# Third block: rates, keys and values by tokens in one stage, a decay spread for two heads at once, and the last norm's spread two tiles later

### What is the reference?

```python
def second_block(x, ...):
    ...                                  # its last step: x = rmsnorm_2(x, norm_f_g)

def third_block(x, meta_tokens, ...):
    h = jnp.concatenate([meta, x], axis=1)
    h = h + hybrid_mixer(rms_norm(h, norm_mix_w[layer]), w_in[layer], ...)
    h = h + conv_ffn_3(rms_norm(h, norm_ffn_w[layer]), ...)
    return rms_norm(h, norm_final_w)[:, N_META:]

def hybrid_mixer(h, w_in, ...):
    proj = h @ w_in
    fox_qkv, fox_f, gdn_qkv, gdn_z, gdn_b, gdn_a, gates = split_cols_3(proj, IN_SPLITS)
    o_fox = forgetting_attention(...)
    gdn_qkv = jax.nn.silu(causal_dwconv(gdn_qkv, gdn_conv_w))
    beta = jax.nn.sigmoid(gdn_b)
    g = -jnp.exp(gdn_a_log) * jax.nn.softplus(gdn_a + gdn_dt_bias)
    o_gdn = gated_delta_rule(q, k, v, beta, g)
    ...

def gated_delta_rule(q, k, v, beta, g):       # 8 heads of 64
    q = l2_norm(q) * (dk ** -0.5)
    k = l2_norm(k)
    ...                                       # split into chunks
    gc = jnp.cumsum(g, axis=-1)
    decay = jnp.exp(jnp.where(tril, gc[..., :, None] - gc[..., None, :], NEG_INF))
    ...
    q_dec = q * jnp.exp(gc)[..., None]                      # q0 in the kernel
    k_tail = k * jnp.exp(gc[..., -1:] - gc)[..., None]      # rates by tokens: tok
    chunk_decay = jnp.exp(gc[..., -1])                      # last_decay
    ...
```

### What was edited?

In `mix_in_3_stage` the spread of the last norm is issued on PE after tile 10 in place of tile 8, its copy on ACT with tile 11 in place of 9, and the closing step of the factor on DVE with tile 15 in place of 14. `gdn_rates_stage` takes in the transposes of keys and values (values first), so that `token_tiles_stage` is no longer called for them; the decay is spread for the two heads of a tile by one matmul with a matrix `pair`, which ACT writes at the start of the stage, and DVE multiplies 128 rows at once (8 operations for 16). The first three copies of rates become one, two warming matmuls go away, and the transposes use PSUM banks 4 to 7 while the spreads turn over banks 2 and 3.

```diff
--- before.py
+++ after.py
@@ -3096,7 +3096,7 @@
                     cols.product(pe, i, beside=beside)
                     if i == SUMS:
                         last_norm.sums(pe)
-                    if i == SUMS + 2:
+                    if i == SUMS + 4:
                         last_norm.spreads(pe)
                     if TURN <= i < TURN + 4:
                         turns(i - TURN)
@@ -3133,7 +3133,7 @@
                     if i in (SUMS + 2, SUMS + 4):
                         first = 2 * (i - SUMS - 2)
                         last_norm.gain(act, range(first, first + 4))
-                    if i == SUMS + 3:
+                    if i == SUMS + 5:
                         last_norm.keep(act)
                     if 0 <= i - 2 < 12:
                         silu(i - 2)
@@ -3210,7 +3210,7 @@
                         rates.sums(dve, link)
                     if i == SUMS + 1:
                         last_norm.invert(dve)
-                    if i == FV + 1:
+                    if i == FV + 2:
                         last_norm.leave_factor(dve, link)
                     if i == FV:
                         nc.vector.memset(fv[HD:P], 0.0).then_inc(padded, 1)
@@ -3295,31 +3295,57 @@
                 nc.gpsimd.tensor_tensor(yg, yg, z, ALU.mult)
 
 
-def gdn_rates_stage(K, heads, q, q0, tok, last_decay, zeroed):
+def gdn_rates_stage(K, heads, q, q0, tok, last_decay, k_wide, zeroed, keys, values):
 
 
     nc = K.nc
+    k_tok = k_wide[0:C3]
+    lots = [(src[:, t, :], to[:, c:c + n, t * P:(t + 1) * P], c, n, to is k_tok)
+            for src, to in ((values[0], values[1]), (keys, k_tok)) for t in range(4) for c, n in ((0, 4), (4, NC3 - 4))]
+    SPREADS, FIRST = 2 * QUAD, 4
     with ExitStack() as local:
-        turned, turned_out, spread, chain, exped, q_filled, q_out, last_in = (K.sem(n) for n in ("rates_turned", "rates_out", "rates_spread", "rates_chain", "rates_exped", "q_filled", "q_out", "last_in"))
+        turned, turned_out, spread, chain, q_filled, q_out, last_in, picked, cleared, tiles_turned, tiles_out = (K.sem(n) for n in (
+            "rates_turned", "rates_out", "rates_spread", "rates_chain", "q_filled", "q_out", "last_in", "pair_picked", "k_tok_cleared", "tok_turned", "tok_out"))
         last_sum = K.buf(local, "last_sum", [8, NC3])
+        pair = K.buf(local, "pair_pick", [8, QUAD, P])
+
+        def rate(n):
+            return K.ps[0:C3, 0, n * NC3 * 8:(n + 1) * NC3 * 8]
+
+        def tile(n):
+            return K.ps[0:C3, 4 + n % 4, :]
+
         with K.stage() as block:
             @block.tensor
             def _(pe):
+                def turn(n):
+                    src, _, c, count, _ = lots[n]
+                    if n >= 4:
+                        pe.wait_ge(tiles_out, n - 3)
+                    for i in range(count):
+                        last = nc.tensor.transpose(tile(n)[:, i * P:(i + 1) * P], src[:, (c + i) * C3:(c + i + 1) * C3], K.ident)
+                    last.then_inc(tiles_turned, 1)
+
                 for n, row in enumerate((1, 2, 3)):
                     for c in range(NC3):
-                        last = nc.tensor.transpose(K.ps[0:C3, n, c * 8:(c + 1) * 8], heads[:, row, c * C3:(c + 1) * C3], K.ident[0:8, 0:8])
+                        last = nc.tensor.transpose(rate(n)[:, c * 8:(c + 1) * 8], heads[:, row, c * C3:(c + 1) * C3], K.ident[0:8, 0:8])
                 last.then_inc(turned, 1)
-                warm(K, 7, 2)
+                for n in range(FIRST):
+                    turn(n)
                 pe.wait_ge(last_in, 1)
                 for h in range(GDN_HEADS):
-                    last = nc.tensor.matmul(K.ps[:, 3, h * NC3:(h + 1) * NC3], K.pick(h, P), last_sum[:], start=True, stop=True)
+                    last = nc.tensor.matmul(K.ps[:, 1, h * NC3:(h + 1) * NC3], K.pick(h, P), last_sum[:], start=True, stop=True)
                 last.then_inc(spread, 1)
-                for h in range(GDN_HEADS):
-                    for c, (lo, hi) in enumerate(HALVES):
-                        n = 2 * h + c
-                        if n >= 4:
-                            pe.wait_ge(q_out, n - 3)
-                        nc.tensor.matmul(K.ps[:, 4 + n % 4, 0:hi - lo], K.pick(h, P), heads[:, 3, lo:hi], start=True, stop=True).then_inc(q_filled, 1)
+                pe.wait_ge(picked, 1)
+                at = FIRST
+                for n in range(SPREADS):
+                    i, (lo, hi) = n // 2, HALVES[n % 2]
+                    if n >= 2:
+                        pe.wait_ge(q_out, n - 1)
+                    nc.tensor.matmul(K.ps[:, 2 + n % 2, 0:hi - lo], pair[:, i, :], heads[:, 3, lo:hi], start=True, stop=True).then_inc(q_filled, 1)
+                    for _ in range(2 if n % 2 else 1):
+                        turn(at)
+                        at += 1
 
             @block.vector
             def _(dve):
@@ -3327,31 +3353,40 @@
                 nc.vector.tensor_copy(last_sum[:], heads[:, 2, :].rearrange("h (c i) -> h c i", i=C3)[:, :, C3 - 1]).then_inc(last_in, 1)
                 dve.wait_ge(turned, 1)
                 flat = tok[:].rearrange("p n c h -> p n (c h)")
-                for n in range(3):
-                    link(nc.vector.tensor_copy(flat[:, n, :], K.ps[0:C3, n, 0:NC3 * 8]))
+                link(nc.vector.tensor_copy(flat[:, 0:3, :], K.ps[0:C3, 0, 0:3 * NC3 * 8].rearrange("p (n x) -> p n x", n=3)))
                 link(nc.vector.tensor_tensor(flat[:, 2, :], flat[:, 2, :], flat[:, 0, :], ALU.mult))
                 dve.wait_ge(spread, 1)
-                sums = K.ps[0:C3, 3, 0:NC3 * 8].rearrange("p (h c) -> p c h", c=NC3)
+                sums = K.ps[0:C3, 1, 0:NC3 * 8].rearrange("p (h c) -> p c h", c=NC3)
                 nc.vector.tensor_tensor(tok[:, 3], sums, tok[:, 1], ALU.subtract).then_inc(turned_out, 1)
-                for h in range(GDN_HEADS):
-                    rows = slice((h % 2) * HD, (h % 2 + 1) * HD)
-                    for c, (lo, hi) in enumerate(HALVES):
-                        n = 2 * h + c
-                        dve.wait_ge(q_filled, n + 1)
-                        nc.vector.tensor_tensor(q0[rows, h // 2, lo:hi], K.ps[rows, 4 + n % 4, 0:hi - lo], q[rows, h // 2, lo:hi], ALU.mult).then_inc(q_out, 1)
+                for n in range(SPREADS):
+                    i, (lo, hi) = n // 2, HALVES[n % 2]
+                    dve.wait_ge(q_filled, n + 1)
+                    nc.vector.tensor_tensor(q0[:, i, lo:hi], K.ps[:, 2 + n % 2, 0:hi - lo], q[:, i, lo:hi], ALU.mult).then_inc(q_out, 1)
 
             @block.scalar
             def _(act):
+                heads_of = pair[:].rearrange("p i (o x) -> p (i o) x", x=HD)
+                nc.scalar.activation(heads_of, K.ident[0:8, 0:8].unsqueeze(2).to_broadcast((8, 8, HD)), ACT.Copy).then_inc(picked, 1)
+
+                def take(n):
+                    _, to, _, count, key = lots[n]
+                    act.wait_ge(tiles_turned, n + 1)
+                    if key:
+                        act.wait_ge(cleared, 1)
+                    nc.scalar.activation(to, tile(n)[:, 0:count * P].rearrange("p (i c) -> p i c", c=P), ACT.Copy).then_inc(tiles_out, 1)
+
+                for n in range(len(lots)):
+                    take(n)
                 act.wait_ge(turned_out, 1)
                 nc.scalar.activation(tok[:, 3], tok[:, 3], ACT.Exp)
                 for o in range(2):
                     rows = slice(o * HD, (o + 1) * HD)
-                    src = K.ps[rows, 3, 0:NC3 * 8].rearrange("p (i o c) -> p i o c", o=2, c=NC3)[:, :, o, :]
+                    src = K.ps[rows, 1, 0:NC3 * 8].rearrange("p (i o c) -> p i o c", o=2, c=NC3)[:, :, o, :]
                     nc.scalar.activation(last_decay[rows], src, ACT.Exp)
 
             @block.gpsimd
             def _(pool):
-
+                nc.gpsimd.memset(k_wide[HD:P], 0.0).then_inc(cleared, 1)
                 for t in zeroed:
                     nc.gpsimd.memset(t[HD:P], 0.0)
 
@@ -3984,9 +4019,8 @@
             kcdT = K.buf(gdn, "gdn_kcdT", [P, NC3, QUAD, C3])
             attnT = K.buf(gdn, "gdn_attnT", [P, NC3, GDN_HEADS, C3])
             value = v_tok[:].rearrange("p c (h i) -> p c h i", i=HD)
-            gdn_rates_stage(K, heads, gin[:, 0:4, 3:3 + T3], q0, tok, last_decay, (wide_k, attnT))
-            token_tiles_stage(K, [(gin[:, b + t, 3:3 + T3], (lambda c, n, to=to, t=t: to[:, c:c + n, t * P:(t + 1) * P]))
-                                  for b, to in ((4, k_tok), (8, v_tok)) for t in range(4)], C3, NC3)
+            gdn_rates_stage(K, heads, gin[:, 0:4, 3:3 + T3], q0, tok, last_decay, wide_k, (attnT,),
+                            gin[:, 4:8, 3:3 + T3], (gin[:, 8:12, 3:3 + T3], v_tok))
             mats = (kcdT, value, attnT)
             gdn_chunk_stage(K, gin, heads, tok, k_tok, v_tok, mats, ins)
             gdn_scan_stage(K, mats, wide_k, q0, last_decay, yg)
```

### Where does the old version spend its time?

How to read it: one execution, slowest core, us unless ns; L and a number is a source line. 1 busy time by engine, 2 the same in 40 slices (tenths; PEclk the granted TensorE clock), 3 DMA queues, 4 the chain that set the end, 5 groups by cost and what they waited for, 6 DMA issues and landing times. The chain is left out here.

```text
span 2993.6 us, 42634 instructions
## 1 busy us (share of the span) xinstructions
PE 2847.0 (95%) x16674; PEld 2396.1 (80%) x16674; DVE 1594.4 (53%) x2426; ACT 1061.4 (35%) x1809; POOL 608.4 (20%) x487
## 2 busy tenths in 40 slices
PE   8989999999999999999999998999898999999998
PEld 6768877778888766857788888976787899999986
DVE  5854557365653464934433338865344335576643
ACT  4362334442222323252322225444343232422223
POOL 2530101121100121440100003344454000111101
PEclk9987899999999999989999999998899899999999
DMA  4200131122222321202222222210000022222221
GB/s 153 93 1 7 64 113 64 41 87 97 94 97 94 110 70 65 92 8 85 92 92 95 96 92 79 72 36 1 6 2 2 31 90 78 85 92 92 89 95 63
DMA packets 60308, 210.62 MB, mean 70 GB/s; under 512 B 7927, under 2 KB 8567, under 8 KB 59991
## 3 DMA queue, kind: packets, MB, share of 16 engines
q1 hardware_dynamic: 58934, 207.39, 19.4%
q10 hardware_dynamic: 1184, 0.59, 0.1%
HBM read 205.84 MB, written 2.10 MB: 69 GB/s over the span
## 5 line engine op out<-in xcount | busy, mean ns | idle before, releaser
L272 PE MATMUL ps<-normed_hi,slab_hi 128*128 128x264 f32 (+2 forms) x2568 | 870.4, 339 | 27.3 <-DVE normed_lo L576 13.8
L274 PE MATMUL ps<-normed_hi,slab_lo 128*128 128x264 f32 (+2 forms) x2568 | 854.8, 333 | 0.0
L273 PE MATMUL ps<-normed_lo,slab_hi 128*128 128x264 f32 (+2 forms) x2568 | 853.9, 333 | 0.0
L153 ACT ACTIVATE slab_hi<-ring 128x1024 fp32r<-128x1024 f32 x376 | 397.4, 1057 | 984.3 <-PE ps L274 970.9
L157 DVE TENSOR_TENSOR slab_lo<-ring,slab_hi 128x1024 fp32r<-128x1024 f32 x360 | 480.1, 1336 | 387.3 <-ACT slab_hi L153 386.9
L272 PEld LDWEIGHTS ps<-normed_hi,slab_hi 128*128 128x128 f32 x2568 | 488.3, 190 | 94.7 <-issue 34.6
L273 PEld LDWEIGHTS ps<-normed_lo,slab_hi 128*128 128x128 f32 x2568 | 488.8, 190 | 51.8 <-issue 4.3
L274 PEld LDWEIGHTS ps<-normed_hi,slab_lo 128*128 128x128 f32 x2568 | 487.0, 190 | 48.7
L272 PE MATMUL ps<-hidden_hi,slab_hi 128*128 128x512 f32 x560 | 220.8, 394 | 5.6 <-DVE hidden_lo L223 5.6
L274 PE MATMUL ps<-hidden_hi,slab_lo 128*128 128x512 f32 x560 | 223.9, 400 | 0.0
L273 PE MATMUL ps<-hidden_lo,slab_hi 128*128 128x512 f32 x560 | 222.0, 397 | 0.0
(11 more groups left out here) (571 smaller groups left out, 4051.7 us busy)
## 6 DMA issues: line engine op xcount, KB each, us to landing
ring<-in_stream SPq DMA_DIRECT2D x376, 512.0 KB, 3.2
h<-in_x SPq DMA_DIRECT2D x8, 256.0 KB, 5.8
mix_y<-in_sgu_b SPq DMA_DIRECT2D x1, 1024.0 KB
out_features<-ffn_hidden SPq DMA_DIRECT2D x2, 512.0 KB, 3.2
xn<-in_c_recip_count SPq DMA_DIRECT2D x1, 512.0 KB, 3.3
rwkv_a<-in_mem SPq DMA_DIRECT2D x1, 512.0 KB, 3.9
rwkv_b<-in_mem SPq DMA_DIRECT2D x1, 512.0 KB, 5.0
sgu_ln<-in_sgu_ln SPq DMA_DIRECT2D x1, 512.0 KB
```

Of the source, the lines that this page charges most:

```text
L153: self.nc.scalar.activation(self.hi[:, n % PARTS, :], self.ring[:, n % SLOTS, :], ACT.Copy).then_inc(self.hi_ready, 1)
L272: nc.tensor.matmul(to, lhsT[0], rhs[0], start=start, stop=False)
L273: nc.tensor.matmul(to, lhsT[0], rhs[1], start=False, stop=False)
L274: return nc.tensor.matmul(to, lhsT[1], rhs[0], start=False, stop=stop)
```

### How long did it take before?

| | before |
|---|---|
| time, median of 3 | 2989.87 us (2989.82 to 2990.77) |
| the profiled execution's own time | 2994.93 us |
| span of its profile | 2993.6 us |
| PE busy | 2847.0 us (95%) |
| PEld busy | 2396.1 us (80%) |
| DVE busy | 1594.4 us (53%) |
| ACT busy | 1061.4 us (35%) |
| POOL busy | 608.4 us (20%) |
| granted TensorE clock, mean | 0.958 |
| moved by DMA | 210.62 MB, mean 70 GB/s |

### Faster or slower?

Change in run time: -0.48%.

| | before | after |
|---|---|---|
| time, median of 10 runs each | 2991.65 us | 2979.02 us |
| lowest and highest of these | 2976.28, 2997.02 us | 2961.42, 2982.09 us |
| ratio | | 0.9952, 95% interval 0.9934 to 0.9969 |
| the profiled execution's own time, its span | 2994.93, 2993.6 us | 2977.77, 2976.5 us |
| PE busy | 2847.0 us | 2839.1 us |

The ratio stands for 14.4 us less of 2991.65 (9.3 to 19.7 us). The forecast was 20 us less and 2970 us, with a range of 2963 to 2977 us.

A forecast was written before the change was run, and what follows sets the result against it. The tensor engine (PE) was taken to set the pace at both places; 10.5 us from the projection and 9.5 us from the rates stage sum to 20 us, giving 2970 us, range 2963 to 2977 us.

The forecast's parts named there:

- The wait for the reciprocal: Third block's projection, after the ninth tile: two products hide PE's 9.8 us wait and slow restart, 11.4 us; gain 10.5 us.
- restarted slowly: Stretch after PE's wait in the third block's projection: mean clock 0.71, about 1.6 us lost.
- about 1 us given back later: Later projection tiles: VectorE is less ahead when GpSimd's norm doubles its times, a tile may wait; 1 us taken off.
- The gain of the rates stage: Rates stage: halved spreads take 6.6 us with transposes among them, stage ends near 2092; gain about 9.5 us.
- The forecast's own figure for half clock in the whole loop: Rates stage's mixed loop: gain 8 us at half clock throughout, beside about 14 us at full clock.

### Why the forecast had the right side and missed the size

The change made the kernel 14.4 us faster (ratio 0.9952, interval 0.9934 to 0.9969). The main cause is the moved spread of the last norm: with that part alone the way from the norm's root to the start of the rates stage took 193.6 us against 204.2 us, 10.6 us less, as in the full change. The rates stage brought 3.8 us (30.96 us against 34.80 us from its first operation on VectorE to the first product of the next stage), and it is the part that the forecast had wrong. The forecast was 20 us, 10.5 and 9.5, and its 2970 us (2963 to 2977) stand against a measured median of 2979.0 us.

**The wait for the reciprocal: right, its size in part by luck.** The forecast said that PE stood 9.8 us for a reciprocal queued on VectorE behind the decay sums, restarted slowly at a cost of 1.6 us, and would now do two products meanwhile, with about 1 us given back later. The wait is gone. The clock over the following products is 1.00 where it was 0.71 before. What came back is 1.7 us: 0.8 us for a slab's low part that VectorE split late, and 0.9 us for a copy by ScalarE. One term was left out: the spread's own matmuls also ran at the low clock before, 2.08 us in all and 0.42 us for one against 0.27 us after, which is worth about 0.9 us. So 9.8 + 1.6 + 0.9 - 1.7 = 10.6 us: the 0.9 us left out and the 0.7 us given back beyond the forecast nearly cancel.

That VectorE would lose lead while GpSimd multiplies is shown in the changed kernel. GpSimd began its products at 1884.31 us:

```profile
1884.25 0.77 DVE L3188 SCALAR_TENSOR_TENSOR gdn_conv<-gdn_in,vecs,gdn_conv 128x528 f32<-128x528 f32 x1
1885.06 1.68 DVE L3189 SCALAR_TENSOR_TENSOR gdn_conv<-gdn_in,vecs,gdn_conv 128x528 f32<-128x528 f32 x1
```

The two steps of the convolution are the same operation on the same shapes, and take 0.77 us and then 1.68 us. The Trainium skill, page "SBUF — State Buffer", section "SBUF: two separate sides", says that a VectorE operation with two SBUF inputs and a GpSimd operation that reads SBUF lock each other out of a shared port pair; this trace agrees, 0.77 against 1.68 us. The lead of three tiles takes this up but for the 0.8 us.

**The gain of the rates stage: the step that failed.** The forecast put the mixed loop of 8 spreads and 36 transposes at 13 us, with 0.82 us a spread and 0.16 to 0.21 us a transpose, and so the stage's end 9.5 us sooner. The loop began 0.5 us sooner, counted from VectorE's first operation of the stage, where the forecast had 1 us; it took 16.8 us, and the stage's end came 5.5 us sooner. The forecast's own figure for half clock in the whole loop was a gain of 8 us, so the clock alone does not make up the miss. By the half-clock paces in the kernel before, 0.88 us for a spread and 0.21 us for a transpose, such a loop would take 14.6 us (an estimate: 8 x 0.88 + 36 x 0.21). One term was mis-sized and one was put at nothing.

- The clock. The transposes were priced between 0.16 us, their mean before, and 0.21 us, their pace at half clock. The granted clock in the loop was 0.80 for the first 3.2 us and 0.50 from there to the end, so all but the first four ran at or near the slow pace. The order decides this: with the 36 transposes ahead of the spreads and nothing else changed they ran at 1.00, 4.46 us for all, and the loop took 9.7 us, although its spreads were then held by their two banks (0.62 us each at full clock, 1.9 us of waits for VectorE); with the spreads ahead it took 13.2 us, and the clock rose during the transposes. Before the change the transposes followed 14 us of spreads at 0.50 to 0.90, came back to 1.00 on the way, and took 7.6 us.
- The turns between the two kinds, which the forecast put at nothing. At half clock a spread held PE 1.17 us until the first transpose behind it started, against 0.88 us from spread to spread before: 0.29 us. The turn back costs too: a group of two transposes held PE 0.59 us until the next spread, one of six 1.44 us, which is 0.21 us a transpose and 0.17 us more. Six of the eight rounds ran so, which makes 2.8 us. What a turn consists of was not taken apart.

**What was left out: the next stage starts cold.** The forecast's sum ended with the stage. In the trace 1.6 of the 5.5 us that the stage gained are lost before the next stage's first product: its eight warming matmuls took 5.86 us against 3.67 us, the clock being 0.50 against 1.00. Before, they hid behind VectorE's fills and the product waited for the last fill; now PE is the later one. With the spreads ahead of the transposes the clock is at its full level there and these 1.6 us come back (5.0 us from first fill to first product, as before). With the rates stage changed alone the same two numbers appear, 5.5 us gained and 1.5 us lost.

The clock's low level has a page's reading beside it: the Trainium skill, page "TensorE: Matmul & The Clock Gate", section "What's actually happening", says that "the default state is throttled, and activity releases the throttle." The runs agree in part: in the mixed loop PE shows busy for 16.50 of 16.50 us (each bank had been cleared 2 us or more before it was filled again), and yet the clock fell to 0.50 and stayed for the last 13.3 us. Busy time as the profile counts it does not tell the clock. Which property of the spreads lets it fall was not tried and stays open.

**How sure the whole times are.** With the norm's part alone the timed gain is 16 us (10 to 22), with the rates part alone 0.6 us (from 4.8 us faster to 3.9 us slower). Together they agree with 14.4 us, but they do not size the parts; the spans between marks do, up to the next stage's first product. Behind it six kernels with the same code differ by up to 3.7 us, so that the rates stage's 3.8 us reach the end of the kernel is not shown by a whole time. The part of the program in front of the change, the same in six kernels, ended anywhere between 1864.1 and 1873.7 us.

### What carries over to other kernels?

Here a wait of PE for a small result that queued on a busy engine was worth its full length plus the slow restart, as ready work could be put in front of it; look whether the slabs and the free banks for that work are there. When two stages of PE work are merged, price each kind at the clock that the merged order will have, add the turns between the kinds (0.29 and 0.17 us here at half clock), and look at the clock it leaves for the stage behind: the same matmuls and transposes took 9.7 us in one order, 13.2 us in another and 16.8 us mixed.

### What did the hardware show that was not expected?

A PE that counts as 100% busy ran at half clock for 13.3 us, from 2067.1 to 2080.4 us, in a mixed loop of 52 matrix instructions, while in another order the 52 had 1.00 for 4.6 us and a mean of 0.88 for 5.5 us. And behind transposes at 1.00 a row of 8-row float32 matmuls with 264 columns, PE busy 4.95 of 5.50 us, had a mean of 0.88, with 0.50 in the stretch that followed.
